# A decoder trunk's RMSNorm scale: by token on 128 partitions and spread by a diagonal product, in place of Ln and Exp on whole rows

**Profiler page.** The page is one execution under the profiler, slowest core; times in us unless marked ns, Lnnn a source line. Parts: engine busy times, 40 slices in busy tenths (PEclk is TensorE's granted clock), DMA queues, the critical chain, the costliest instruction groups (busy, mean ns, idle before and its releaser), DMA issues. The chain is left out here.

```text
span 2644.5 us, 29672 instructions
## 1 busy us (share of the span) xinstructions
PE 2529.8 (96%) x11892; PEld 2074.4 (78%) x11892; DVE 1470.9 (56%) x1794; ACT 713.6 (27%) x1091; POOL 1286.0 (49%) x739
## 2 busy tenths in 40 slices
PE   6899999999999989999988999999999999899996
PEld 5688777888888878887776887778888888788875
DVE  6977855773343442353778677477533333424546
ACT  3030213243333330124222010234333333211132
POOL 4322221458878754443433322224678787445431
PEclk9999999999999999999999999999999999999998
DMA  3221102112222251311132110121232323322111
GB/s 149 79 61 57 52 33 81 56 64 85 83 81 87 72 199 50 125 49 48 48 122 76 53 48 32 45 84 40 80 96 72 95 73 99 148 106 70 48 49 64
DMA packets 60601, 202.30 MB, mean 76 GB/s; under 512 B 8104, under 2 KB 16552, under 8 KB 56240
## 3 DMA queue, kind: packets, MB, share of 16 engines
q1 hardware_dynamic: 32544, 116.41, 14.2%
q10 hardware_dynamic: 27920, 83.99, 8.8%
HBM read 161.01 MB, written 32.54 MB: 73 GB/s over the span
## 5 line engine op out<-in xcount | busy, mean ns | idle before, releaser
L1674 POOL TENSOR_TENSOR w_hi<-w_raw,zero 128x1024 fp32r<-128x1024 f32 (+1 forms) x145 | 275.4, 1899 | 1119.1 <-PE proj L1729 1104.1
L1727 PE MATMUL proj<-h_hi,w_hi 128*128 128x512 f32 x1792 | 716.6, 400 | 54.5 <-DVE conv_raw L658 21.7
L1728 PE MATMUL proj<-h_hi,w_lo 128*128 128x512 f32 x1792 | 703.8, 393 | 0.0
L1729 PE MATMUL proj<-h_lo,w_hi 128*128 128x512 f32 x1792 | 703.5, 393 | 0.0
L1727 PEld LDWEIGHTS proj<-h_hi,w_hi 128*128 128x128 f32 x1792 | 340.7, 190 | 133.8 <-issue 56.5
L1728 PEld LDWEIGHTS proj<-h_hi,w_lo 128*128 128x128 f32 x1792 | 340.8, 190 | 72.0 <-issue 3.3
L1729 PEld LDWEIGHTS proj<-h_lo,w_hi 128*128 128x128 f32 x1792 | 340.1, 190 | 72.4
L1678 POOL TENSOR_TENSOR w_lo<-w_raw,w_hi 128x1024 fp32r<-128x1024 f32 (+1 forms) x145 | 389.2, 2684 | 11.4
L976 DVE TENSOR_TENSOR x<-x,proj 128x512 f32<-128x512 f32 x128 | 87.6, 686 | 331.8 <-PE proj L1729 331.8
L1685 POOL TENSOR_TENSOR w_lo<-w_raw,w_hi 128x512 fp32r<-128x512 f32 x120 | 183.4, 1529 | 97.4 <-ACT w_hi L1284 97.4
L1685 POOL TENSOR_TENSOR w_lo<-turns,w_hi 128x512 fp32r<-128x512 f32 x120 | 181.0, 1509 | 62.0 <-ACT w_hi L1284 62.0
(11 more groups left out here) (274 smaller groups left out, 4338.2 us busy)
## 6 DMA issues: line engine op xcount, KB each, us to landing
w_raw<-weights SPq DMA_DIRECT2D x170, 512.0 KB, 3.3
act_spill<-act ACTq DMA_DIRECT2D x44, 512.0 KB, 5.3
turns<-weights SPq DMA_DIRECT2D x40, 512.0 KB, 4.2
h_whole<-act_spill ACTq DMA_DIRECT2D x12, 1024.0 KB, 9.8
ffn_b_whole<-act_spill ACTq DMA_DIRECT2D x8, 1024.0 KB, 5.9
w_raw<-weights SPq DMA_DIRECT2D x16, 384.0 KB, 3.0
x<-x_in ACTq DMA_DIRECT2D x8, 512.0 KB, 8.2
ml_d<-rows_spill ACTq DMA_DIRECT2D x64, 64.0 KB, 3.3
```

The lines of the kernel that those rows point to most:

```text
L1674: g.tensor_tensor(whi[:, slot, 0:n], w, zero1[:, 0:1].to_broadcast([P, n]), ALU.add).then_inc(w_hi_made, 1)
L1727: pe.matmul(out, wh, rhi, start=first, stop=False)
L1728: pe.matmul(out, wl, rhi, start=False, stop=False)
L1729: return pe.matmul(out, wh, rlo, start=False, stop=final)
```

**Timings so far.**

| | before |
|---|---|
| median of 3 runs | 2642.05 us (2640.53 to 2646.28) |
| profiled execution, its own time | 2646.28 us |
| its span | 2644.5 us, 29672 instructions |
| TensorE matmul (PE) busy | 2529.8 us, 96% |
| VectorE (DVE) busy | 1470.9 us, 56% |
| ScalarE (ACT) busy | 713.6 us, 27% |
| GpSimd (POOL) busy | 1286.0 us, 49% |
| granted TensorE clock, mean | 0.98 |

**Task.**

```python
def rmsnorm(x, g):
    xf = x.astype(jnp.float32)
    y = xf * lax.rsqrt(jnp.mean(xf * xf, axis=-1, keepdims=True) + EPS)
    return (y * g.astype(jnp.float32)).astype(x.dtype)

def hybrid_layer(x, ...):
    h = rmsnorm(x, norm_mix)
    z = h @ w_in
    ...
    y_ret = retention(rq, rk, rv, rg, positions, ret_gn)      # ends in a norm of each head
    y_pool = pool_mix(pu, pool_w, pool_scale)
    y_ml = mlstm(mq, mk, mv, mo, mi, mf, conv_w, conv_b, b_igate, b_fgate, mlstm_gn)
    x = x + jnp.concatenate([y_ret, y_pool, y_ml], axis=-1) @ w_out
    h = rmsnorm(x, norm_ffn)
    gu = h @ w_gate_up
    x = x + (jax.nn.silu(gu[..., :D_FF]) * gu[..., D_FF:]) @ w_down
    hp = rmsnorm(x, norm_ple)
    x = x + jax.nn.sigmoid(hp @ w_ple_gate) * (p_i @ w_ple_proj)
    return x
# after both layers: rmsnorm(x, norm_final)
```

**Modification.** In the seven norms of whole rows, `sums` now multiplies each 128 tokens of `acc` (as the stationary operand) with one column of 1/D, so that the mean of a half lies as 128x4, a token on each partition. ScalarE takes the square root of 128x4 (`roots`), VectorE its reciprocal and a 128x512 block of four diagonals (`norm_rows`), TensorE multiplies a matrix of ones with it (`spread_rstd`), and ScalarE copies the result to `rstd` (`rows_out`). The first sum takes banks 0 and 1 of `aux`, the row banks 2 and 3. The places at which the steps stand are set anew in each norm. In the retention's `spread`, which keeps Ln and Exp, the two loops over the halves become one.

```diff
@@ -153,7 +154,7 @@
 
 
 def norm_fills(i):
-    return [(("row", i, 0), 0), (("row", i, 1), 1)]
+    return [(("sum", i, 0), 0), (("sum", i, 1), 1), (("row", i, 0), 2), (("row", i, 1), 3)]
 
 
 def plan_aux():
...
@@ -325,9 +327,10 @@
         aux = ctx.enter_context(nc.psum_tensor("aux", [P, 4, HALF], F32))
 
         ident = const[:, C_ID:C_ID + P]
-        mean_all = const[:, C_ONE:C_ONE + P]
+        ones = const[:, C_ONE:C_ONE + P]
         eps_c, one_c = small[:, 0:1], small[:, 1:2]
         mprev = small[0:MH, 8:8 + NCH]
+        rt_c, rc_c = small[:, 16:24], small[:, 24:32]
         den_c, mean_c = small[:, 32:36], small[:, 40:44]
         stat = sb("stat", [P, NCH, MH])
         tmp16 = sb("tmp16", [P, 16])
...
@@ -543,10 +547,16 @@
                 count(mark)
                 return vec_step.at(L, steps[0])
 
-            def norm_rows(L, i):
-
-                for h in range(2):
-                    v.wait_ge(rstd_made.sem, rstd_made.at(L, 2 * i + h + 1))
+            def norm_rows(L, i, halves_of=(0, 1)):
+
+                for h in halves_of:
+
+                    v.wait_ge(aux_read(("sum", i, h)), aux_read_at(L, ("sum", i, h)))
+                    v.reciprocal(rc_c[:, 4 * h:4 * h + 4], rt_c[:, 4 * h:4 * h + 4]).then_inc(rc_sig.sem, 1)
+                    v.wait_ge(rc_sig.sem, rc_sig.at(L, 2 * i + h + 1))
+                    v.tensor_tensor(diag[:, h, :, :], ident.unsqueeze(1).to_broadcast([P, 4, P]),
+                                    rc_c[:, 4 * h:4 * h + 4].unsqueeze(2).to_broadcast([P, 4, P]),
+                                    ALU.mult).then_inc(diag_made.sem, 1)
 
             def low_part(L, k, c, h, scale, to=None):
 
...
@@ -1143,6 +1153,8 @@
                         v.memset(convraw[:, :, 0:CONV - 1], 0.0).then_inc(vec_step.sem, 1)
                         v.wait_ge(vec_step.sem, step_at(L))
                         norm_rows(L, 0)
+                        for h in range(2):
+                            v.wait_ge(aux_read(("row", 0, h)), aux_read_at(L, ("row", 0, h)))
                     elif what == "half":
                         evacuate(L, *args)
                     elif what == "unit":
...
@@ -1203,8 +1215,11 @@
                         for c in range(0, KC, 2):
                             ffn_low(L, c, 1)
                         minus_t1(L)
+                        norm_rows(L, 1, (0,))
                         t2(L)
-                        norm_rows(L, 1)
+                        norm_rows(L, 1, (1,))
+                        for h in range(2):
+                            v.wait_ge(aux_read(("row", 1, h)), aux_read_at(L, ("row", 1, h)))
                     elif what == "ffn":
                         plain_gate(L, 0)
                         minus_t4(L)
...
@@ -1220,6 +1235,8 @@
                         ffn_down(L)
                     elif what == "ple_proj":
                         norm_rows(L, 2)
+                        for h in range(2):
+                            v.wait_ge(aux_read(("row", 2, h)), aux_read_at(L, ("row", 2, h)))
                     elif what == "ple_gate":
                         for j in range(16 + 2):
                             if j < 16:
...
@@ -1239,10 +1256,11 @@
                                 add_square(L, 32, j - 2)
                 assert steps[0] == VEC_STEPS, steps[0]
 
+            norm_rows(DEPTH, 0)
             for j in range(16):
                 h, c = divmod(j, 8)
                 if c == 0:
-                    v.wait_ge(rstd_made.sem, rstd_made.at(DEPTH, h + 1))
+                    v.wait_ge(aux_read(("row", 0, h)), aux_read_at(DEPTH, ("row", 0, h)))
                 v.scalar_tensor_tensor(x[:, c, hs(h)], x[:, c, hs(h)], mix_gain[:, c:c + 1], rstd[:, h, :],
                                        ALU.mult, ALU.mult).then_inc(result, 1)
 
...
@@ -1256,16 +1274,17 @@
                 a.wait_ge(sq_added.sem, sq_added.at(L, base + j - 1))
                 a.activation(sqr[:, j % 2, :], x[:, c, hs(h)], ACT.Square).then_inc(sq_made.sem, 1)
 
-            def root(L, i):
+            def roots(L, i):
 
                 for h in range(2):
-                    name = ("row", i, h)
-                    a.wait_ge(aux_done.sem, aux_at(L, name))
-                    a.activation(rstd[:, h, :], abank(name), ACT.Ln, bias=eps_c).then_inc(aux_read(name), 1)
+                    a.wait_ge(aux_done.sem, aux_at(L, ("sum", i, h)))
+                    a.activation(rt_c[:, 4 * h:4 * h + 4], aux[:, h, 0:4], ACT.Sqrt,
+                                 bias=eps_c).then_inc(aux_emptied[h].sem, 1)
+
+            def rows_out(L, i):
                 for h in range(2):
-                    name = ("row", i, h)
-                    a.wait_ge(aux_read(name), aux_read_at(L, name))
-                    a.activation(rstd[:, h, :], rstd[:, h, :], ACT.Exp, scale=-0.5).then_inc(rstd_made.sem, 1)
+                    a.wait_ge(aux_done.sem, aux_at(L, ("row", i, h)))
+                    a.activation(rstd[:, h, :], aux[:, 2 + h, :], ACT.Copy).then_inc(aux_emptied[2 + h].sem, 1)
 
             def high_part(c, h, scale, to=None):
 
...
@@ -1424,7 +1443,8 @@
                         for j in range(16 if L > 0 else 0):
                             h, c = divmod(j, 8)
                             high_part(c, h, mix_gain[:, c:c + 1])
-                        root(L, 0)
+                        roots(L, 0)
+                        rows_out(L, 0)
                         if L == 0:
 
                             a.wait_ge(unit_done.sem, unit_done.at(L, 2))
...
@@ -1548,8 +1568,6 @@
                             a.wait_ge(aux_done.sem, aux_at(L, name))
 
                             a.activation(KZ[:, hs(h)], abank(name), ACT.Ln, bias=eps_c).then_inc(aux_read(name), 1)
-                        for h in range(2):
-                            name = ("rv", p, h)
                             a.wait_ge(aux_read(name), aux_read_at(L, name))
                             a.activation(KZ[:, hs(h)], KZ[:, hs(h)], ACT.Exp, scale=-0.5).then_inc(ret_rstd.sem, 1)
                     elif what == "early_high":
...
@@ -1584,7 +1602,8 @@
                         for j in range(4):
                             a.activation(sum_whole(2, j), x[:, 2 * j, hs(1)], ACT.Copy,
                                          scale=gain(2 * j)).then_inc(made_b12.sem, 1)
-                        root(L, 1)
+                        roots(L, 1)
+                        rows_out(L, 1)
                     elif what == "ffn":
                         t_high(L, 0, 1, 4)
                         plain_silu(L, 0)
...
@@ -1609,9 +1628,14 @@
                             a.activation(pp[:, k // 2, hs(k % 2)], pbank(u, kk),
                                          ACT.Copy).then_inc(emptied[bank(u, kk)].sem, 1)
                         a.activation(mix_gain, par[:, A_NEXT:A_NEXT + KC], ACT.Copy).then_inc(gains_kept, 1)
-                        for k in range(16):
+                        for k in range(8):
                             out(k)
-                        root(L, 2)
+                        roots(L, 2)
+                        for k in range(8, 12):
+                            out(k)
+                        rows_out(L, 2)
+                        for k in range(12, 16):
+                            out(k)
                     elif what == "ple_gate":
                         for j in range(16 + 1):
                             if j < 16:
...
@@ -1622,7 +1646,8 @@
                             if j >= 1:
                                 square(L, 32, j - 1, lambda c, h, jj: a.wait_ge(x_ple.sem, x_ple.at(L, jj + 1)))
 
-            root(DEPTH, 0)
+            roots(DEPTH, 0)
+            rows_out(DEPTH, 0)
             for j in range(16):
                 h, c = divmod(j, 8)
                 a.wait_ge(result, j + 1)
...
@@ -1815,7 +1840,7 @@
                 if b == 0:
                     fill_read(0)
                 elif b == 1:
-                    for name in (("row", 1, 0), ("row", 1, 1)):
+                    for name in (("sum", 1, 0), ("sum", 1, 1), ("row", 1, 0), ("row", 1, 1)):
                         pe.wait_ge(aux_read(name), aux_read_at(L, name))
                 else:
                     pe.wait_ge(combined.sem, combined.at(L, 4 * (b - 1)))
...
@@ -1842,9 +1867,19 @@
                         pe.wait_ge(first_sum, KC - 1)
                     else:
                         pe.wait_ge(sq_added.sem, sq_added.at(L, base + 15 + h))
-                    name = ("row", i, h)
-                    pe.wait_ge(aux_read(name), aux_free_at(L, name))
-                    pe.matmul(abank(name), mean_all, acc[:, h, :], start=True, stop=True).then_inc(aux_done.sem, 1)
+                    pe.wait_ge(aux_read(("sum", i, h)), aux_free_at(L, ("sum", i, h)))
+                    for t in range(4):
+                        ins = pe.matmul(aux[:, h, t:t + 1], acc[:, h, P * t:P * t + P], const[:, C_PART:C_PART + 1],
+                                        start=True, stop=True)
```

(29 more changed lines are left out.)

**Estimate beforehand.** The prediction took TensorE as the limit over most of the span, VectorE in the convolution stage after a layer's first norm. Terms 8 + 4 + 3 + 3 - 1.5 gave about +16 us, with overlaps +14 us: 2656 us, range 2646 to 2665 us.

**Effect.** Run time went up by 1.5%.

| | before | after |
|---|---|---|
| median | 2641.48 us (4 runs, 2640.53 to 2646.28) | 2683.95 us (4 runs, 2678.79 to 2686.70) |
| ratio | | 1.0154, 95% interval 1.0135 to 1.0175 |
| span of the profiled execution | 2644.5 us | 2678.7 us |

A forecast was written before the change was run, and what follows sets the result against it.

The forecast's parts named there:

- The rival: Whole kernel: the norms' added work and hand-offs make the loss, retention is worth 3 us; no chance given.
- Retention: End of a retention pair: alternating Ln and Exp makes four table loads of two, partly hidden; +1.5 us a layer, +3 us.
- The diagonal ahead of the FFN: Norm ahead of the FFN: TensorE waits for the second diagonal behind t2, about +2 us in each layer, +4 us.
- TensorE's added records: Norms: eight one-column products, sixteen records, estimated at 1.3 us; six of seven norms pay in the chain, about +8 us.
- First norm: First norm: row products also wait for the end of the first units, VectorE starts about 3 us later; +3 us.
- The end: Last sum to VectorE's first product: less ScalarE work, but reciprocal, diagonal and second product added; about -1.5 us.

**Why the prediction was wrong, and where it was right.**

The direction was right, +42.5 us were measured, and the prediction said +14 us and at most +23 us. The main cause of the measured outcome is the order of ScalarE's calls at the end of a retention pair: that edit alone, made on the kernel before, costs 19.2 us (2660.66 against 2641.47 us), and undoing it in the changed kernel gives 18.4 us back. Second come the token-wise norms themselves: with the retention's order and the place of the second diagonal both put back, the kernel is still 13.8 us slower than before (2655.27 against 2641.47 us). Third comes the place of the second diagonal, behind a step of VectorE (t2) ahead of the FFN, worth 10.3 us (2665.56 us with only the retention's order put back, 2655.27 us with both). The rival, that the norms' own added work makes nearly all of the loss, fell: with only the two orders put back, 28.7 of the 42.5 us are gone.

**Retention: right about the event, wrong by a factor of six on its price.** The prediction said that alternating Ln and Exp at the end of a pair makes four table loads of two, that the second Ln comes some 3 us later, and that TensorE's rotation product of the next pair waits for it: the wait grew from 0.87 to 3.95 us, just so. It called part of that hidden and put down 3 us for both layers; the cost was 18.4 to 19.2 us. That part is hidden is true: a wait of TensorE for VectorE further on, 3.84 us in each layer, is gone. The step that failed is that the path was followed to the first engine that waits and no further. What comes next on ScalarE are fourteen copies that wait for a unit of TensorE that is now late, and two copies that TensorE's scores need stand behind them in program order. Before, no wait of the scores for ScalarE was listed; now TensorE idles 5.39 us there in each layer. In the retention of both layers its listed waits grew from 11.2 to 22.0 us, and this 10.8 us is the size of the new wait of the scores. The rest of the cost fits the half-speed stretches of the clock, of which the two traces have 13.6 us before and 23.8 us after in the retention, up to 5.1 us of time.

The queue is shown by experiment: with seven of the fourteen copies moved behind the two, and the four loads kept, 14.0 of the 19.2 us vanish, and the wait of the scores falls from 10.8 to 1.8 us in total. TensorE's waits in the retention fall by 4.7 us only, since a wait of 4.3 us for VectorE comes back. The other part went with half-speed stretches, 23.8 us of them in the trace with one loop and 6.8 us with the copies split; how much of that the moved copies brought about, and how much was luck of the profiled execution, is not separated.

**Clock: not in the sum at all.** Each new idle stretch of TensorE of 4 to 5.5 us in the changed kernel's trace came with a granted clock near 0.5 (1.2 instead of 2.4 GHz) around it or right behind it, for 3.4 or 6.8 us; in the norm ahead of the first layer's FFN the clock was 0.51 in the 7 us from 553 us on, and full before the change. A stretch of 6.8 us at 1.2 GHz costs busy TensorE up to half of it, 3.4 us. A wait was therefore mostly worth more than its own length. How much more is not fixed: the same wait of 3.95 us for the second Ln stands eight times in the four traces of kernels that alternate Ln and Exp, with a stretch of 6.8 us three times, of 3.4 us four times, and once with none.

**The diagonal ahead of the FFN: right place, wrong size.** The second diagonal is made behind t2, four operations of VectorE that took 2.72 us before, and the prediction put TensorE's wait for it at 2 us in each layer. In the first layer t2 took 6.45 us while GpSimd's two operations on 128x1024 weights ran (547.84 to 552.69 us), and TensorE waited 5.50 us, then ran at half clock. The step that failed is t2's duration: before, the same GpSimd work met another VectorE step (5.33 us for four operations that take 2.72 us elsewhere), on which nothing hung. In the second layer the wait was 1.72 us, near the forecast. With both diagonals made ahead of t2 the kernel took 2674.67 instead of 2683.95 us: t2 still took 6.51 us in the first layer, and TensorE had no wait for a diagonal left. The Trainium skill ("SBUF — State Buffer", "Who interferes with whom") says that only the port pair shared by VectorE and GpSimd contends and that it is an exclusive lock. The trace agrees in the effect, VectorE's four operations at 6.45 instead of 2.72 us under GpSimd's two; the lock itself is not seen.

**TensorE's added records: right as a kind, low by a quarter.** The mean's eight one-column products add sixteen records to a norm. 1.3 us were estimated for them, on the ground that a column moves less than 128 but loads the same weights; they took 1.68 us in the chain, against 1.78 us with 128 columns. So the columns hardly count. The weight load of 128 columns, which both forms have, is the likely pace, 105 ns a record. The Trainium skill ("TensorE: Matmul & The Clock Gate", "LDWEIGHTS (loading the stationary operand)") gives P / 1.2 ns for the load of P columns, which makes an estimate of 107 ns for 128. The trace agrees in the pace; the records of the loads themselves are 187 to 192 ns long and overlap. In the embedding norms, where nothing else changed on the path, the loss is 1.9 us each. The forecast counted six norms at 1.3 us; the stages of the traces show the cost in five.

**First norm: no cost found.** The forecast was +3 us for a later start of VectorE. Its first product began at 47.84 us instead of 48.33 us; over all traces it began at 46.11 to 48.33 us in three with the old norm, and at 47.25 to 48.08 us in five with the new one. The trace of after is 4.5 us ahead of that of before when the first layer's retention starts, and that is not the change's: the kernel with only the retention's order changed is ahead there by 5.2 us too, and the profiled execution of before was 4.8 us above its median.

**The end: right sign, less of it.** The forecast was -1.5 us from the last sum to VectorE's first product; measured are 6.16 against 6.48 us, -0.3 us. TensorE runs at half clock there (0.50), as it did before: the sixteen records of the sums take 3.57 us, where the chain elsewhere has them at 1.68 us, and two records of the spread follow with 1.93 us, so the short ScalarE calls gave back little.

**What is left.** The norms with both orders put back cost 13.8 us. The sixteen added records take 1.84 us from the start of the first to the end of the last; five times that, 9.2 us, is an estimate of their part. Up to 3.4 us more are a half-speed stretch of 6.8 us ahead of the second layer's FFN, which was gone in the trace with 128 columns. That leaves about 1 us, inside the scatter of these runs (2651.99 to 2660.74 us). The kernel with 128 columns took 2652.47 us (2649.51 to 2655.11 us), so the worth of the stretch is not settled by the times.

**What to carry to other kernels.**

When a call is delayed, follow the late engine's own queue: what stands behind it in program order, who needs that, and which slack it has, down to the next point that was already tight. Count also the waits that the delay absorbs: here 3.84 us a layer of waiting for VectorE went away, and the new cost began only where the slack ended. Where two functions load a table at each switch, take each over all halves before the switch, since each alternation is a load of 1.28 us in series. And price a new wait on TensorE with the clock that it may bring down, and a VectorE step at its price under GpSimd (here 6.45 against 2.72 us) if its timing moves.

**What the runs showed of the hardware that had not been expected.**

- Records of one column cost nearly as much as records of 128: 1.68 against 1.78 us for sixteen in float32.
- After the same wait of 3.95 us, TensorE's clock fell to half for 6.8 us, for 3.4 us or, once in eight, not at all.
- In the second layer's norm ahead of the FFN a half-speed stretch began within 3 us of the one-column records in four traces of four, with TensorE nearly without a gap, and in none of four without them, the one with 128 columns among these. In five other norms of each of the same four traces the same records were followed by none so soon. Whether they bring it on is open.
- A switch of tables cost 1.28 us and no more: Ln ended at 1735.24 us, the load ran from 1735.25 us, and Exp began at 1736.55 us. The Trainium skill ("ScalarE: Activation LUTs", "What ACT_TABLE_LOAD costs") gives the same 1283 ns and adds a drain of about 1380 ns to each switch; there was no such gap here, and the measurement decides.
